# A one-core decoder block: two gate rows summed by ones on TensorE, the state coefficients moved into C, B and the gate bias laid out by the host

### Which function is being tuned?

```python
mod = silu(c) @ w_ada + b_ada                 # w_ada (1024, 6144)
sh1, sc1, gt1, sh2, sc2, gt2 = split(mod, 6)  # 1024 each
h = rms_norm(x, g_mix) * (1 + sc1) + sh1
u, q, k, v, ga, gb = split(h @ w_in)          # 512,512,512,512,1024,1024
# S5: 32 groups of 16 channels, 64 complex states each
bbar = coef * (b_re + i b_im)                 # coef[g, p] from a, log_dt
xs   = scan(abar, einsum(u, bbar))            # over 256 positions
y    = Re(einsum(c_re + i c_im, xs)) + d * u
y_a  = glu(gelu(y) @ w_glu);   y_b = attention(rotary(q), rotary(k), v) @ w_attn_o
x = x + gt1 * ((sigmoid(ga) * y_a + sigmoid(gb) * y_b) @ w_out)
h2 = rms_norm(x, g_ffn) * (1 + sc2) + sh2
x = x + gt2 * moe(h2)      # top 4 of 32 experts, w_gu 1024x2048, w_down 1024x1024 each
out = rms_norm(x, g_final)
```

### What was edited?

- `in_b` now holds B transposed and spread into blocks by the host, without the coefficients: 512 KB instead of 256 KB, straight into `BT`. DVE's six products, ACT's four masked copies, its copy into `BT`, and PE's `b_columns` go.
- The coefficients are multiplied into C by DVE: `weighted_c`, six operations on 128x512, right behind the semaphore `phases`. ACT's negation of C goes; its sign is taken into the last operation.
- `b_u(0)` and `b_u(1)` become one call, `b_u(0, 1)`, with its four row groups next to each other, into banks 4 to 7.
- `gate_row` goes. `gate_products(n)` multiplies the summed weights of a gate by 128 (or 64) columns of ones, so that the row stands on all partitions at once; DVE adds a bias row that the host has laid out (`in_gates`, 768 KB, one more DMA of SP behind `xs_read`) and writes `gate_mix` or `gate_ffn`. `modulation_products` is left with sh2 or sc2 alone, two products instead of four, and its transposes are 64 wide. `modulation_products(1)` moves from ahead of the GLU to behind its second quarter of n = 0, and first waits for DVE's `gate_mix`.

```diff
-            sp.dma_start(b_in.rearrange("p r s c -> p (r s c)"), b_laid[:, :]).then_inc(S["const_in"], 16)
+            sp.dma_start(BT.rearrange("p r m n -> p (r m n)"), b_laid[:, :]).then_inc(S["const_in"], 16)
...
             sp.wait_ge(S["xs_read"], KW)
+            sp.dma_start(gates[:, 0:D + W], gate_laid[:, :]).then_inc(S["gates_in"], 16)
             half_gu(0, 1, 0), half_gu(0, 1, 1)
...
             proj(2, 0)
-            b_columns()
             turned_columns(0)
             proj(2, 1, (0,))
-            b_u(0)
+            b_u(0, 1)
             proj(2, 1, (1, 2, 3))
             proj(3, 0)
-            b_u(1)
             turned_columns(1)
             proj(3, 1)
...
+                if n == 1:
+                    pe.wait_ge(S["row_sb"], 1)
                 pe.wait_ge(S["ada_used"], KD * n)
                 pe.wait_ge(S["ones_set"], 1)
-                for j in range(4):
-                    last = mm(ps[32 * j:32 * j + 32, MOD_BANK[n], :], ones[:, 0:32], ada_sum[n][:, 512 * j:512 * j + 512],
+                for j in range(2):
+                    own = 512 * (2 * (2 - n) + j)
+                    last = mm(ps[32 * j:32 * j + 32, MOD_BANK[n], :], ones[:, 0:32], ada_sum[n][:, own:own + 512],
                               start=True, stop=True, skip_group_check=True)
...
+            def gate_products(n):
+
+                pe.wait_ge(S["ada_used"], KD * n)
+                pe.wait_ge(S["ones_set"], 1)
+                for h in range(2):
+                    if n == 1:
+                        last = mm(ps[:, 6 + h, :], ones[:, :], ada_sum[1][:, 512 * h:512 * h + 512], start=True, stop=True, skip_group_check=True)
+                    else:
+                        last = mm(ps[CAP * h:CAP * h + CAP, 7, :], ones[:, 0:CAP], ada_sum[2][:, D + 512 * h:D + 512 * h + 512],
+                                  start=True, stop=True, skip_group_check=True)
                 last.then_inc(S["row_up"], 1)
...
             pe.wait_ge(S["y_skip"], KW)
-            modulation_products(1)
+            gate_products(1)
             pe.wait_ge(S["gelu"], 1)
...
-                    if n == 0 and kk == 0:
+                    if n == 0 and kk == 1:
+                        modulation_products(1)
+                    if n == 0 and kk == 2:
                         modulation_columns(1)
                 last.then_inc(w_used, 1)
-                if n == 2:
-                    pe.wait_ge(S["ya_set"], 1)
-                    gate_row(0)
...
                 if n == 2:
                     modulation_products(2)
+                    gate_products(2)
                     router_shift()
...
             item(0, 0, 1, first=True, odd=32)
-            gate_row(1)
             item_table()
...
+            def weighted_c():
+
+                cr, ci = (sprm[:, j, :].unsqueeze(2).to_broadcast([P, ST, 2 * C]) for j in (3, 4))
+                c0, c1 = (CT[:, r].rearrange("p m (s c) -> p (m s) c", s=4) for r in range(2))
+                t0, t1 = (tmp[:, r, :].rearrange("p (s c) -> p s c", s=ST) for r in range(2))
+                link(V.tensor_tensor(t0, c1, ci, ALU.mult))
+                link(V.tensor_tensor(t1, c0, ci, ALU.mult))
+                link(V.tensor_tensor(c0, c0, cr, ALU.mult))
+                link(V.tensor_tensor(c1, c1, cr, ALU.mult))
+                V.tensor_tensor(c0, c0, t0, ALU.subtract).then_inc(S["c_set"], 1)
+                V.scalar_tensor_tensor(c1, t1, -1.0, c1, ALU.mult, ALU.subtract).then_inc(S["c_set"], 1)
+                dve.wait_ge(S["c_set"], 2)
...
             V.engine_nop().then_inc(S["phases"], 1)
+            weighted_c()
...
             attended(1)
-            ada_part(8)
+            dve.wait_ge(S["gates_in"], 16)
+            dve.wait_ge(S["row_up"], 1)
+            V.tensor_tensor(gate_mix, ps[:, 6:8, :].rearrange("p b n -> p (b n)"), gate_mix, ALU.add).then_inc(S["row_sb"], 1)
+            ada_part(8), ada_part(9)
             modulation(1)
-            for a in range(9, 13):
+            for a in range(10, 13):
...
             expert_of(0)
+            dve.wait_ge(S["row_up"], 4)
+            V.tensor_tensor(gate_ffn, ps[:, 7, :], gate_ffn, ALU.add).then_inc(S["row_sb"], 1)
```

More of the change, by code:

```diff
@@ L112, in b_layout, with gate_layout @@
 def b_layout(b_re, b_im):
-    return np.concatenate([b[0].reshape(ST, 2, N, C).transpose(1, 2, 0, 3).reshape(P, ST * C) for b in (b_re, b_im)], axis=1)
+    out = np.zeros((4, 2, C, 2, KW, 2, N), np.float32)
+    for r, w in enumerate((b_re, b_im)):
+        w = w[0].reshape(KW, 4, 2, N, C)
+        for q in range(2):
+            out[:, q, :, r, :, q, :] = w[:, :, q].transpose(1, 3, 0, 2)
+    return out.reshape(P, 2 * KW * P)
+def gate_layout(b_ada):
+    out = np.zeros((P, D + W), np.float32)
+    out[:, 0:D] = b_ada[0, 2 * D:3 * D]
+    for h in range(2):
+        out[CAP * h:CAP * h + CAP, D:] = b_ada[0, 5 * D + W * h:5 * D + W * h + W]
+    return out
 def c_layout(c_re, c_im):
@@ L665, in proj, with b_u @@
                     last.then_inc(w_used, 1)
-            def b_u(j):
-                if j == 0:
+            def b_u(*pairs):
+                if pairs[0] == 0:
                     pe.wait_ge(S["proj_sb"], 1)
-                    pe.wait_ge(S["BT_sb"], 1)
+                    pe.wait_ge(S["const_in"], 48)
                 else:
-                    pe.wait_ge(S["scanned"], 4 * j)
+                    pe.wait_ge(S["scanned"], 4 * pairs[0])
                 for r in range(2):
[L675 to L680, removed]
+                    for j in pairs:
+                        for q in range(2):
+                            s = 2 * j + q
+                            a = 32 * (s % 4)
+                            last = mm(ps[:, BU_BANK[j] + q, T * r:T * r + T], BT[a:a + 32, r, s // 4, :], uT[a:a + 32, s // 4, :],
+                                      start=True, stop=True, skip_group_check=True)
+                last.then_inc(S["bu_up"], len(pairs))
             def c_x(m):
@@ L695, in c_x @@
                 last.then_inc(S["xs_read"], 1)
[L697 to L705, removed]
             def turned_columns(n):
@@ L806, in modulation_columns @@
                 for cb in range(4):
-                    last = nc.tensor.transpose(ps[:, MOD_BANK[n], P * cb:P * cb + P], modrow.rearrange("p (n b) -> p b n", b=RUN)[:, cb, :], ident)
+                    last = nc.tensor.transpose(ps[:, MOD_BANK[n], CAP * cb:CAP * cb + CAP],
+                                               modrow[0:CAP].rearrange("p (n b) -> p b n", b=RUN)[:, cb, :], ident[0:CAP, 0:CAP])
                 last.then_inc(S["modT_up"], 1)
-            def gate_row(n):
-                pe.wait_ge(S["mod2_sb"], n + 1)
-                for k in range(KD):
-                    t = (GT1, GT2)[n] + k
-                    rows, bank = (slice(0, P), 6 + k // 4) if n == 0 else (slice(CAP * (k // 4), CAP * (k // 4) + CAP), 7)
-                    own = ps[rows, bank, :].rearrange("p (n b) -> p b n", b=RUN)[:, k % RUN]
-                    last = mm(own, mod[:, t:t + 1].to_broadcast([P, rows.stop - rows.start]), ident, start=True, stop=True, skip_group_check=True)
+            def gate_products(n):
+                pe.wait_ge(S["ada_used"], KD * n)
+                pe.wait_ge(S["ones_set"], 1)
+                for h in range(2):
+                    if n == 1:
+                        last = mm(ps[:, 6 + h, :], ones[:, :], ada_sum[1][:, 512 * h:512 * h + 512], start=True, stop=True, skip_group_check=True)
+                    else:
+                        last = mm(ps[CAP * h:CAP * h + CAP, 7, :], ones[:, 0:CAP], ada_sum[2][:, D + 512 * h:D + 512 * h + 512],
+                                  start=True, stop=True, skip_group_check=True)
                 last.then_inc(S["row_up"], 1)
@@ L1312, in _ @@
             sigmoid_b(0)
-            act.wait_ge(S["row_up"], 2)
-            nc.scalar.copy(gate_mix, ps[:, 6:8, :].rearrange("p b n -> p (b n)")).then_inc(S["row_sb"], 1)
             sigmoid_b(1)
@@ L1372, in _ @@
             item(0, first=True)
-            act.wait_ge(S["row_up"], 4)
-            nc.scalar.copy(gate_ffn, ps[:, 7, :]).then_inc(S["row_sb"], 1)
             with act.Fori(1, EXPERTS) as i:
```

51 lines of the change are left out of this document (15 added, 36 removed).

### What did one profiled run look like?

The page is one execution under the profiler, slowest core; times in us unless marked ns, Lnnn a source line. Parts: engine busy times, 40 slices in busy tenths (PEclk is TensorE's granted clock), DMA queues, the critical chain, the costliest instruction groups (busy, mean ns, idle before and its releaser), DMA issues.

```text
span 1158.0 us, 17087 instructions
## 1 busy us (share of the span) xinstructions
PE 1122.6 (97%) x6970; PEld 491.0 (42%) x6970; DVE 442.8 (38%) x952; ACT 140.9 (12%) x313; POOL 105.1 (9%) x142
## 2 busy tenths in 40 slices
PE   8999999999999999999999999999999999999996
PEld 6657788544333333333333333333333333333332
DVE  7857668263222333332222322222222222222224
ACT  3222240231000000000000000000000000000002
POOL 6496810000000000000000000000000000000000
PEclk9999999999999999999999999999999999999999
DMA  9983389999999999999999999999999999999994
GB/s 385 393 305 102 101 335 400 421 349 422 423 427 434 428 428 430 431 430 430 430 434 429 429 432 430 431 425 431 431 430 431 430 431 432 431 431 426 427 424 202
DMA packets 39839, 459.46 MB, mean 397 GB/s; under 512 B 3732, under 2 KB 4248, under 8 KB 16120
## 3 DMA queue, kind: packets, MB, share of 16 engines
q1 hardware_dynamic: 39088, 458.09, 94.3%
q10 hardware_dynamic: 712, 0.81, 0.2%
HBM read 457.83 MB, written 1.05 MB: 396 GB/s over the span
## 4 chain that ended last, share of the span: by engine, by line
PE 78%; DMA 18%; DVE 1%; ACT 1%; issue 1%; SPq 1%; DVEq 0%
PE ps L1086 30%; PE ps L1133 17%; DMA ring<-in_w_gu 16%; PE ps L662 5%; PE ps L1054 4%; PE ps L998 3%; PE ps L847 2%; PE ps L659 2%; PE ps L1110 2%; PE ps L865 2%; DMA ring<-in_first 1%; PE ps L830 1%; PE ps L922 1%; PE ps L623 1%; PE ps L629 1%; PE ps L1118 1%
## 5 line engine op out<-in xcount | busy, mean ns | idle before, releaser
L1086 PE MATMUL ps<-ring,zone 128*64 128x512 f32 x1024 | 227.0, 595 | 9.6 <-DMA ring<-in_w_gu 9.6
L1133 PE MATMUL ps<-ring,tmp 128*64 128x512 f32 x1012 | 224.2, 594 | 10.4 <-ACT tmp L1363 10.4
L1086 PE MATMUL ps<-zone 128*64 128x512 f32 x1024 | 227.2, 595 | 1.3 <-DMA zone<-in_w_gu 1.2
L1854 DVE TENSOR_TENSOR x_tok<-x_tok,ps 128x512 f32<-128x512 f32 x128 | 81.9, 681 | 261.4 <-PE ps L1054 260.1
L1086 PEld LDWEIGHTS ps<-ring,zone 128*64 128x64 f32 x1024 | 70.7, 137 | 161.6 <-issue 143.5
L1133 PEld LDWEIGHTS ps<-ring,tmp 128*64 128x64 f32 x1012 | 83.2, 137 | 130.7 <-issue 130.7
L1086 PEld LDWEIGHTS ps<-zone 128*64 128x64 f32 x1024 | 70.7, 137 | 154.1 <-issue 146.9
L1360 ACT ACTIVATE tmp<-hT 128x256 f32<-128x256 f32 x64 | 23.9, 417 | 722.8 <-DVE hT L1869 722.8
L1869 DVE TENSOR_SCALAR hT<-ps 128x256 f32<-128x256 f32 x64 | 24.2, 419 | 189.9 <-PE ps L1086 189.9
L1848 DVE TENSOR_TENSOR tmp<-ps,zone 128x512 f32<-128x512 f32 x32 | 22.1, 691 | 162.8 <-PE ps L1133 162.8
L1054 PE MATMUL ps<-tmp,xn_tok 64*128 64x512 f32 x248 | 70.0, 641 | 0.0
(11 more groups left out here) (339 smaller groups left out, 889.5 us busy)
## 6 DMA issues: line engine op xcount, KB each, us to landing
ring<-in_w_down SPq DMA_DIRECT2D x60, 2048.0 KB, 17.8
zone<-in_w_gu SPq DMA_DIRECT2D x23, 4096.0 KB, 26.9
ring<-in_w_gu SPq DMA_DIRECT2D x23, 4096.0 KB, 29.2
zone<-in_w_gu SPq DMA_DIRECT2D x14, 2048.0 KB, 13.1
ring<-in_w_gu SPq DMA_DIRECT2D x13, 2048.0 KB, 14.1
ring<-in_w_ada SPq DMA_DIRECT2D x16, 1024.0 KB, 13.1
ring<-in_w_in SPq DMA_DIRECT2D x12, 1024.0 KB, 14.6
ring<-in_w_gu SPq DMA_DIRECT2D x10, 1024.0 KB, 9.5
```

The costliest lines, as they stand in the source:

```text
L1086: last = mm(ps[CAP * h:CAP * h + CAP, b, :], hg[:, 2 * j + kk, :], w[:, kk, D * b + 512 * h:D * b + 512 * h + 512], start=False, stop=(j = ...
L1133: last = mm(ps[CAP * h:CAP * h + CAP, 3, :], actT[:, q, j, :], row[:, 512 * h:512 * h + 512], start=False, stop=(j == DN_PIECES - 1 and q ...
L1854: V.tensor_tensor(x_tok[:, t, 512 * h:512 * h + 512], x_tok[:, t, 512 * h:512 * h + 512], ps[:, bank + h, :], ALU.add).then_inc(S["comb_ad ...
```

### How fast was the old version?

| | |
|---|---|
| median of 3 runs | 1161.6 us (1161.04 to 1162.45) |
| the profiled execution's own time | 1159.92 us |
| its span (first to last instruction) | 1158.0 us |
| busy: PE, DVE, ACT, POOL | 97%, 38%, 12%, 9% |
| moved by DMA | 459.46 MB, mean 397 GB/s |
| granted TensorE clock | 0.998 |

### What was predicted before the run?

DMA was taken as the bound, with early PE shifts passed on one to one: +0.9 (turned_columns(1)) +0.55 (GLU, output projection) -0.9 (gate_row(1)) = +0.5 us, 1162.1 us on 1161.6; range from a little under 1159.3 to 1164.3.

### Faster or slower?

The changed kernel takes **1164.39 us** (median of 20 executions, 1161.37 to 1166.44) against 1160.29 for the kernel before (20 executions, 1159.24 to 1162.46). The forecast was +0.5 us and no change. The profiled execution is one of the slowest of the twenty (its time 1166.36, span 1164.5), so it shows more than the median.

What follows compares the result with a forecast made beforehand.

Steps and rivals of the forecast that it cites:

- its own signs of being wrong: Wrong if weighted_c runs at 0.7, PE waits in the GLU, or item 0 and the end move opposite ways.
- no further wait: After rotary(1), recurrence(1) and POOL's products for j = 1 would be ready before PE asks; no size.
- The bound: DMA, full at 430 GB/s from 330 us; the end is set by when it fills for good plus remaining bytes.
- the rule for counting: PE shifts before about 252 us move everything behind one to one; PE savings after that are worth at most 0.9 us.
- Four at once: Merged b_u: its four row groups run at once, so it costs no more than one call's 1.06 us.
- weighted_c takes 0.7 + 5 x 1.52 = 8.3 us: DVE after phases: six operations, five slowed to 1.52 us each beside POOL's doubling, ending at 66.3 us.
- no contention: Rival: DVE and POOL do not hinder each other, weighted_c ends at 62.2; sum -2.3, 1159.3 us; chance 0.22.
- whole instructions in turns: Rival: five weighted_c operations each wait for a whole POOL one, 1.9 us each; sum +2.6 to +3.6, 1164.7 us; chance 0.10.
- turned_columns(1) 0.9 us later, after a wait of 2.8 us: PE waits for DVE's later rotary(1), ending at 76.3 us, and begins turned_columns(1) at 76.35.
- +0.55 us: PE in GLU and output projection: 4.8 us of work goes, 5.3 comes, including two transpose sets at 0.35 each.
- -0.9 of it counts: Item 0: removing gate_row(1) saves PE 1.36 us, of which 0.9 us counts at the end.
- Extra bytes: 256 KB more of B and 768 KB for gates fit in free DMA time: no cost; rival +2.9, chance 0.08.

Runs made afterwards that it cites:

- the change with late issues: The changed kernel with ACT's five DMA issues of the router's arrays moved behind its two sigmoids, nothing else: 1161.39 us, ratio 1.0008 to the kernel before.
- the fillers: The kernel before with ten idle products of 128 columns put ahead of gate_row(1) in item 0: 1161.93 us, ratio 1.0009.
- the gate half: The kernel before with only gate_products, host-laid bias rows and smaller modulation products; B, C and b_u as before: 1161.48 us, ratio 1.0017.
- the coefficient half: The kernel before with only the part on B and C (B's blocks from host, weighted_c, merged b_u), gates as before: 1161.36 us, ratio 1.0015.

### Why was the prediction right or wrong?

The forecast of +0.5 us and no change was too low by 3 us. Its upper end was 2.7 us above before (1164.3 on 1161.6) and the measurement is 3.5, on the side that had a chance of 0.18. Two of its own signs of being wrong came: PE waits 1.06 us for the gate's sums at the GLU, and item 0 begins 4.7 us later in the profile, not 1.4 plus or minus 1. That its absolute figure, 1162.1, misses 1164.39 by only 2.3 is luck: it started from a median of three executions, 1161.6, where twenty have 1160.29. Three steps failed: a wait priced by its length alone, transposes of half width put at 0.35 us, and *"no further wait"*.

The bound and the rule for counting held: DMA moves 430 GB/s from 330 us on, and PE's shifts up to item 0 come through to the end within 1.2 us, about what the runs can tell. The steps, as the prediction put them:

- *"Four at once"* in the merged `b_u` and 0.87 us for `b_columns`: right. What follows is 2.08 us earlier at the scores where nothing waits.
- *"weighted_c takes 0.7 + 5 x 1.52 = 8.3 us"*: right, 8.2, and 4.2 where POOL is silent. This was the step with the most at stake, and the rivals on both sides of it fall: no contention (0.69 each) and whole instructions in turns (1.9 each). The rule of the Trainium skill (SBUF — State Buffer, "SBUF: two separate sides") has the loser blocked for a whole instruction; the five operations came 1.49 us apart, less than 0.69 + 1.04, and the measurement decides.
- *"turned_columns(1) 0.9 us later, after a wait of 2.8 us"*: the wait was 2.08, since `rotary(1)` took 3.2 us and not 3.7, and PE was only 0.2 us late by it (the change with late issues). **What the step left out is what PE does after waiting**: in part of the executions the granted clock fell to 0.50 behind it, and transposes and products took 0.7 and 1.05 us longer. Of the three profiles with the wait two have the fall, and they are 1.66 us behind the third at the scores. The Trainium skill has the clock as a thing that activity holds up and idle time lowers (TensorE: Matmul & The Clock Gate, "What's actually happening"); the traces agree in direction, and show that the same wait of 2.1 us is followed by a fall in one execution and not in another. Why is open. I had the rows for a wait and priced it by its length alone.
- *"+0.55 us"* for GLU and output projection: 1.88. The products went as said (0.98 and 1.01 to the next start, 1.79 for the pair on the whole array). The transposes half as wide were put at 0.35 between "0.24 and 0.47"; they took 0.62 and stretched their neighbours, 0.8 in all, twice. Both ends of that range were wrong, because the upper one assumed that less data can't take longer. That is 0.9 of the 1.3 us missed; what went was 0.2 us less than I had added up (to the next start, 0.99 and 0.88 for the two sets of sums and not 1.07 and 1.0), and the products that came were 0.2 more.
- *"No further wait"*: wrong at the gate sums. PE had come 0.1 us behind DVE before (175.00, while DVE's operation at 175.04 shows it just free), and `ada_part` 7 hung on ACT. An ACT issue of 1.42 us took that away: 0.95 us. The new waits that I did look for (`gate_mix` in the GLU, `gate_ffn`) cost nothing.
- *"-0.9 of it counts"* for `gate_row(1)`: neither shown nor refuted: by the table 0.7, from the fillers 1.0 (0 to 2.1) for 2.4 us, and by the profiles' stretch from item 0 to the end 1.4, as the difference of the two groups' means. Its size stays open.
- *Extra bytes*: nothing that could be measured, as forecast.

The sum by measured sizes, an estimate: 0.2 at 76 us, 1.7 for the clock and 1.0 at the gate sums, each in half to three quarters of the executions, 1.9 for the gate half's products, -0.7: 2.7 to 3.4, against 3.5 (2.7 to 4.3) measured. The shares are a guess, since one execution of each kernel has a trace. Why an issue on ACT takes 0.5 us in one execution and 1.3 to 1.4 in the next was not settled. In three of the nine profiles with early issues the second one was long, twice with the new transfer and once without it; in a fourth, the coefficient half's, the pair behind it took 1.39 us instead of 0.92, and PE waited 0.56 us ahead of the sums.

The best version keeps the coefficients in C and B from the host, leaves the gates as they were, calls `weighted_c` before `rotary(0)` and issues the router's transfers behind the sigmoids: 1158.04 us, 2.8 us faster than before (1.7 to 3.9).

### What carries over to other kernels?

A wait that a change brings to a busy TensorE is not priced by its length: look whether the granted clock falls behind it, in several executions, and if it may, move the work or fill the wait. Put VectorE work with two SBUF inputs where GpSimd is silent, even if the gap beside it looks long enough. An operation on a smaller shape is bounded from above by its neighbour only if a row of that shape has shown it; and where an engine is on time by 0.1 us, anything ahead of its supplier's supplier, a DMA issue too, is on the path.

### What did the runs show of the hardware that was not expected?

- After an idle of PE of 2.08 us the granted clock went to 0.50 for some 3 to 4 us in two profiles, and after one of 2.10 us at the same instruction it stayed at 1.00 in a third. Executions of the change fall into two groups by their mean clock, 2.9 us apart.
- Four transposes of 64 rows by 64 columns took 0.62 us to the next start, four of 128 by 128 took 0.47; the products before and behind were 0.1 us longer beside the narrow ones.
- The second DMA issue of a group on ACT took 0.48 us in six profiles and 1.27 to 1.42 in three, and 0.56 in the five whose group stands later in ACT's order.
- Five VectorE operations with two SBUF inputs, 0.69 us each alone, started every 1.49 us beside GpSimd operations of 1.04 us; operations of the same size that read PSUM kept 0.69 us beside the same GpSimd work.
